# A mixture-of-experts block on one core: TensorE's second expert pack moves into the loop of the middle packs

### What does this kernel compute?

```python
weights = pg_top * pe_top
expert_ids = g_idx * EXPERTS_PER_GROUP + e_idx
combine = jnp.sum(jax.nn.one_hot(expert_ids, N_EXPERTS, dtype=f32) * weights[..., None], axis=1)
out = jnp.zeros((t, d), f32)
for e in range(N_EXPERTS):                       # w_gate, w_up: 1024 x 512, w_down: 512 x 1024
    a = jax.nn.silu(hf @ w_gate[e]) * (hf @ w_up[e])
    out = out + combine[:, e:e + 1] * (a @ w_down[e]).astype(f32)
```

### What does the change do?

The branch now stands after pack 0. Its first side, for large counts, holds pack 1 written out, the later rounds, and a copy of the loop and of pack 7. Its second side, the common path, waits for pack 1's gate units and then runs the loop from pack 1 on, followed by pack 7. So that pack 1 has the form of the loop, GpSimd copies its first 512 KB from the work tile to the ring place, and TensorE waits for that. The gain is loaded during pack 0, by ScalarE's queue once the copy is done, and spread right after pack 0. Runs of 8 or more filler matmuls become a loop of one matmul: three runs of 9 in pack 0, three of 8 in pack 7.

```diff
--- before.py
+++ after.py
@@ -256,6 +256,7 @@
         route_in = sem("route_in")
         ffn_in = sem("ffn_in")
         head_in = sem("head_in")
+        head_moved = sem("head_moved")
         fin_in = sem("fin_in")
         fin_psum = sem("fin_psum")
         fin_ready = sem("fin_ready")
@@ -679,6 +680,10 @@
             times_gain(LAST)
             norm_factor(1)
             route_weights()
+            pool.wait_ge(head_in, 16)
+            pool.wait_ge(expert_units, 1)
+            nc.gpsimd.tensor_copy(slots[slot_of(units_before(1))][0][:, 0:HEAD * FF],
+                                  head.rearrange("p k n -> p (k n)")).then_inc(head_moved, 1)
             for b in range(TB):
                 pool.wait_ge(meansq, 2 + TB + b)
                 nc.gpsimd.tensor_tensor(stat[:, 4 + b:5 + b], stat[:, 2 + b:3 + b], halfneg[:, 0:1], ALU.pow).then_inc(rstd, 1)
@@ -802,7 +807,8 @@
                     keep_weights(o, done, 2)
                 act.wait_ge(*gate_used)
                 nc.scalar.activation(silu, bank[0][:], ACT.Silu).then_inc(silu_ready[o], 1)
-                if o == 0 and done == OVER_AT:
+                if o == 0 and done == 1:
+                    act.wait_ge(head_moved, 1)
                     act.dma_start(g_fin[0:1, :], norm_final.unsqueeze(0)).then_inc(fin_in, 16)
                 act.wait_ge(actT_psum[o], done)
                 nc.scalar.activation(actT, bank[0][:].rearrange("p (c s) -> p c s", c=KF),
@@ -824,7 +830,7 @@
 
             for pk in range(OVER_AT):
                 expert_pack(0, pk + 1, gate_used(pk), routing=pk == 0)
-                if pk == 1:
+                if pk == 0:
                     for h in range(2):
                         act.wait_ge(fin_psum, h + 1)
                         nc.scalar.activation(g_fin[:, 512 * h:512 * h + 512], bank[h][:], ACT.Copy).then_inc(fin_ready, 1)
@@ -1295,7 +1301,11 @@
 
             def keep_clock(to, n):
 
-                for _ in range(n):
+                if n < 8:
+                    for _ in range(n):
+                        MM(bank[to][:, 0:P], ident[:], ident[:], start=True, stop=True)
+                    return
+                with pe.Fori(0, n) as _:
                     MM(bank[to][:, 0:P], ident[:], ident[:], start=True, stop=True)
 
 
@@ -1596,14 +1606,11 @@
                         MM(bank[4 + 2 * b + h][:], wselT[:, b, :], y_sb[:, 512 * h:512 * h + 512],
                            start=False, stop=True, skip_group_check=True)
 
-            def whole_gate_up(o, done, to, of_expert, first_rows=None):
+            def whole_gate_up(o, done, to, of_expert):
 
                 for k in range(KD):
                     for e in range(PACK):
-                        wt = of_expert[e][:, FF * k:FF * k + FF]
-                        if first_rows is not None and e == 0 and k < HEAD:
-                            wt = first_rows[:, k, :]
-                        ins = MM(bank[to][quarter(e), :], xT[:, k, quarter(e)], wt,
+                        ins = MM(bank[to][quarter(e), :], xT[:, k, quarter(e)], of_expert[e][:, FF * k:FF * k + FF],
                                  start=k == 0, stop=k == KD - 1)
                 ins.then_inc(up_psum[o], 1)
 
@@ -1619,7 +1626,7 @@
                 gather(o, (3, 4, 5, 6, 7))
                 pe.wait_ge(wselT_ready[o], done)
 
-            def whole_pack(o, done, units, loaded_of, first_rows=None):
+            def whole_pack(o, done, units, loaded_of):
 
 
                 tokens_in(o, done)
@@ -1627,7 +1634,7 @@
                 pe.wait_ge(xT_act[o], done * 2)
                 pe.wait_ge(xT_dve[o], done)
                 for i in range(2):
-                    whole_gate_up(o, done, i, loaded_of(i), first_rows if i == 0 else None)
+                    whole_gate_up(o, done, i, loaded_of(i))
                     pe.wait_ge(up_psum[o], done * 2 - 1 + i)
                     pe.sem_inc(units, PACK)
                 turn_act(o, done)
@@ -1772,18 +1779,28 @@
 
             pe.wait_ge(h2_ready, TB)
             first_pack()
-            pe.wait_ge(head_in, 16)
-            whole_pack(0, OVER_AT, expert_units, second_loaded, head)
             spread_gain()
+            pe.wait_ge(head_moved, 1)
+
+            def middle_packs(from_pack):
+                with pe.Fori(from_pack, PACKS - 1) as pk:
+                    whole_pack(0, pk + 1, expert_units, loaded_in_turn(pk))
+
             pe.wait_ge(most_ready, 1)
             most_r = pe.value_load(most[0:1, 0:1], min_val=0, max_val=T)
             with pe.If(most_r > SLOTS):
+                whole_pack(0, OVER_AT, expert_units, second_loaded)
                 over_experts()
                 pe.sem_inc(over_done, 1)
-            with pe.Fori(OVER_AT, PACKS - 1) as pk:
-                whole_pack(0, pk + 1, expert_units, loaded_in_turn(pk))
-            last_gate_up()
-            last_down()
+                middle_packs(OVER_AT)
+                last_gate_up()
+                last_down()
+            with pe.Else():
+                for v in range(units_before(1), units_before(1) + PACK):
+                    expert_loaded(v)
+                middle_packs(1)
+                last_gate_up()
+                last_down()
 
 
 def in_tiles(w, tiles, columns):
```

### What does the profiler show before the change?

The page is one execution under the profiler, slowest core; times in us unless marked ns, Lnnn a source line. Parts: engine busy times, 40 slices in busy tenths (PEclk is TensorE's granted clock), DMA queues, the critical chain, the costliest instruction groups (busy, mean ns, idle before and its releaser), DMA issues.

```text
span 690.0 us, 7699 instructions
## 1 busy us (share of the span) xinstructions
PE 542.4 (79%) x3319; PEld 329.4 (48%) x3319; DVE 207.0 (30%) x455; ACT 68.4 (10%) x142; POOL 43.8 (6%) x74
## 2 busy tenths in 40 slices
PE   8999999999999999897747473485567447359785
PEld 7888888888888655352232140141123114014252
DVE  4898996969623133010000010010000001000002
ACT  3010000001111122110010000010000001001002
POOL 6000211111200012000000000000000000000000
PEclk9999999999999999999879797798789789778998
DMA  8970903364269959999999999999999999999994
GB/s 335 421 323 0 362 5 122 123 245 153 91 269 429 368 225 395 459 430 427 430 435 442 434 433 426 429 426 437 445 433 437 433 426 429 429 445 431 408 425 204
DMA packets 11262, 241.80 MB, mean 350 GB/s; under 512 B 1505, under 2 KB 1633, under 8 KB 3938
## 3 DMA queue, kind: packets, MB, share of 16 engines
q1 hardware_dynamic: 10800, 239.83, 82.4%
q10 hardware_dynamic: 434, 1.58, 0.6%
HBM read 240.35 MB, written 1.05 MB: 350 GB/s over the span
## 4 chain that ended last, share of the span: by engine, by line
PE 50%; DMA 48%; DVE 1%; issue 0%; ACT 0%; SPq 0%; POOL 0%; PEldq 0%; DVEq 0%
DMA all_slots<-in_middle 40%; PE bank L1310 28%; PE bank L1614 7%; DMA all_slots<-in_last_third 6%; PE bank L1455 4%; PE bank L1322 2%; PE bank L1657 2%; PE bank L1679 1%; PE bank L1299 1%; DMA all_slots<-in_mix 1%; PE bank L1416 1%; PE bank L1428 1%; PE bank L1726 1%; PE bank L1475 0%; PE bank L1532 0%
## 5 line engine op out<-in xcount | busy, mean ns | idle before, releaser
L1310 PE MATMUL bank<-all_slots 128*128 128x256 f32 x896 | 195.9, 380 | 0.0
L1310 PEld LDWEIGHTS bank<-all_slots 128*128 128x128 f32 x896 | 169.5, 190 | 25.7 <-issue 1.3
L1606 PE MATMUL bank<-all_slots,work_region 128*32 128x512 f32 x764 | 101.5, 689 | 59.1 <-DMA all_slots<-in_middle 57.6
L1614 PE MATMUL bank<-all_slots,work_region 128*32 128x512 f32 x384 | 51.0, 692 | 48.4 <-DMA all_slots<-in_middle 48.4
L1606 PEld LDWEIGHTS bank<-all_slots,work_region 128*32 128x32 f32 x764 | 27.1, 124 | 128.5 <-issue 65.5
L1221 DVE TENSOR_TENSOR work_region<-work_region,bank 128x512 f32<-128x512 f32 x8 | 8.2, 1030 | 192.0 <-PE bank L1606 158.1
L1614 PEld LDWEIGHTS bank<-all_slots,work_region 128*32 128x32 f32 x384 | 13.0, 127 | 82.5 <-DMA all_slots<-in_middle 43.3
L1226 DVE COPY work_region<-bank 128x512 f32<-128x512 f32 x7 | 4.8, 691 | 119.8 <-PE bank L1614 104.2
L1567 PE MATMUL bank<-work_region,h_region 128*128 128x128 f32 x224 | 29.5, 289 | 8.0 <-issue 8.0
L1567 PEld LDWEIGHTS bank<-work_region,h_region 128*128 128x128 f32 x224 | 28.7, 205 | 11.7 <-issue 11.7
L1455 PE MATMUL bank<-all_slots,work_region 128*128 128x512 f32 (+2 forms) x80 | 29.2, 512 | 0.0
(11 more groups left out here) (235 smaller groups left out, 430.4 us busy)
## 6 DMA issues: line engine op xcount, KB each, us to landing
all_slots<-in_mix SPq DMA_DIRECT2D x16, 2048.0 KB, 9.7
all_slots<-in_first SPq DMA_DIRECT2D x10, 2048.0 KB, 14.9
all_slots<-in_middle SPq DMA_DIRECT2D x1, 4096.0 KB, 16.6
all_slots<-in_last_slices SPq DMA_DIRECT2D x1, 4096.0 KB, 39.4
all_slots<-in_last_slices SPq DMA_DIRECT2D x2, 2048.0 KB, 46.1
all_slots<-in_last_left SPq DMA_DIRECT2D x2, 2048.0 KB, 38.1
all_slots<-in_mix SPq DMA_DIRECT2D x4, 512.0 KB, 6.8
all_slots<-in_first SPq DMA_DIRECT2D x2, 1024.0 KB, 9.3
```

The source lines that it names most:

```text
L1310: ins = MM(dst, w[:, k, n * P:(n + 1) * P], rhs[:, k, :], start=k == 0, stop=k == kn - 1)
L1606: ins = MM(bank[to][quarter(e), :], xT[:, k, quarter(e)], wt, start=k == 0, stop=k == KD - 1)
L1614: ins = MM(bank[2 + h][quarter(e), :], actT[:, c, quarter(e)], of_expert[e][:, D * c + 512 * h:D * c + 512 * h + 512], start=c == 0, stop= ...
```

### How fast was the old version?

| what | value |
| --- | --- |
| time, median of 3 runs | 690.94 us (690.81 to 691.41) |
| the profiled execution's own time | 692.08 us |
| its span | 690.0 us |
| TensorE busy with matmuls | 542.4 us, 79% |
| VectorE, ScalarE, GpSimd busy | 207.0, 68.4, 43.8 us |
| DMA, mean over the span | 350 GB/s, 241.80 MB |
| DMA busy share by 40ths of the span | 8970903364269959999999999999999999999994 |
| the chain that ended last | PE 50%, DMA 48% |
| of it, DMA of the middle packs' weights | 40% |
| mean granted clock of TensorE | 0.916 |

### What was expected?

The prediction took the weight transfers on the full DMA engines to bound the kernel, with late ring places and filler loops letting the queue run dry. It summed 691 + 2.5 us to a likeliest 693.5 us, range 690.3 to 699.0.

### What happened to the run time?

About level: a run takes 0.26% more time than it did.

The changed kernel takes 693.58 us (median of 10 runs, 692.91 to 694.87) against 692.04 us before (10 runs, 690.81 to 692.47; the first three of them gave the 690.94 us above). The ratio is 1.0026, 95% interval 1.0017 to 1.0035: slower by 1.2 to 2.4 us.

What follows compares the result with a forecast made beforehand.

Steps and rivals of the forecast that it cites:

- The weight stream sets the end: From 300 to 676 us weight transfers bound the kernel; TensorE matters only if late ring places let the queue run empty.
- The stretch of gain, branch and loop entry: Its 9.94 us move between pack 0 and pack 1; pack 1's gather starts at about 313.6 us, not 303.64.
- the 14.41 assumed: Time in us from gather to the end of gate in the loop's pack, applied to pack 1: places free at 328.0.
- The slack of 3.1 us: From pack 1's gate places free (328.0) to its down weights landing (331.1), less a transfer's start-up.
- the filler loops: In pack 0, 27 trips losing 0.1 to 0.3 us each end it 2.7 to 8.1 us later; queue dry 0 to 5 us.
- This rival: Trips hidden behind running matmuls, pack 1's gate places free before 331.1: time stays at 691.0 us; chance of same 0.37.
- Three loops of 8 in pack 7: Lose 0.8 to 2.4 us each against 0.28 us idle before the third columns, mostly absorbed by waits for landings.
- Nothing is taken off the chain: The change removes nothing from the chain of waits, since pack 1's written-out code cost it no wait.
- the sum of 2.5 us: The net loss forecast for the whole kernel, added to the 691 us before.

Runs made afterwards that it cites:

- 33 fillers: Kernel before with a loop of 33 filler matmuls added between pack 0 and pack 1: 692.23 us, ratio 0.9999 (0.9991 to 1.0008).
- 53 fillers: Kernel before with a loop of 53 filler matmuls added between pack 0 and pack 1: 697.06 us, ratio 1.0072 (1.0059 to 1.0085).
- the second profile of the changed kernel: The changed kernel, unaltered, run again in the second group beside the kernel before: 693.55 us, ratio 1.0017 (1.0006 to 1.0029).

### Why was the prediction right?

The main cause of the slower time: TensorE frees the ring places of pack 1's gate weights 12.9 us later (328.51 against 315.60 us), and the queue of weight transfers, full until then, runs out of work on about half of the DMA engines. By the packet records the 16 engines stand idle for 39% of the microsecond from 329 to 330 us, and the stream behind stays 1.4 us late (the 200th megabyte is through at 585.52 against 584.14 us). Lateness alone is enough. The kernel before with nothing added but 41 filler matmuls between pack 0 and pack 1 freed the places at 328.58 and took 693.91 us, a ratio of 1.0025 (1.0014 to 1.0036); the changed kernel on the same chip gave 1.0017 (1.0006 to 1.0029). Lateness is also needed. With the whole new form of the program kept and only the spreading of the gain moved to behind the loop, the places were free at 324.50 and the ratio was 0.9991 (0.9982 to 1.0000).

Point by point:

- *The weight stream sets the end, so the question is whether TensorE frees a place too late.* Right. With 33 fillers TensorE was 9.9 us later and the time stayed at 0.9999 of before.
- *The stretch of gain, branch and loop entry moves from behind pack 1, where transfers are queued up, to in front of it, and pack 1's gate places come free at 328.0 us.* Right, measured 328.51. The stretch grew from 9.94 to 11.03 us, and from gather to the end of gate took 13.62 us in place of the 14.41 assumed.
- *The slack of 3.1 us, to the landing of the last queued transfer at 331.1 and less a start-up that got no size, is used up by the filler loops, which make pack 0 end 2.7 to 8.1 us later.* This is the step that failed, in both of its halves.
  - The loops in pack 0 took 2.27 us for 9 fillers, the same as written out, and pack 0's last matmuls began only 0.1 us later (300.26 against 300.13).
  - The slack was nearly nothing without them. With the places freed at 332.70 the loss was 5.02 us, at 328.58 it was 1.86 us, and at 328.51 in the changed kernel 1.54 us. With one microsecond lost for each microsecond late, each puts the last moment without loss at about 327 (327.7, 326.7 and 327.0), some 4 us ahead of that landing. So the changed kernel was 1 to 2 us too late with no help from the loops.
  - Those 4 us are mostly not start-up. The landing at 331.1 is that of the last of sixteen parts; in the kernel before the DMA engines finished their parts one after another from 328.27 to 330.65 us, and in the changed kernel those that were done stood idle. With 53 fillers, where the queue ran empty, the start-up from issue to first packet was 0.97 us, and the issue stood 0.14 us behind the end of the gate matmuls. An estimate from these three numbers is that the places had to be free at 327.2 us (328.27 less 0.97 and 0.14).
- *If the trips are hidden and the places come free before 331.1, the time stays at 691.0 us.* This rival's condition came true and its time did not, for the same reason.
- *Three loops of 8 in pack 7 lose 0.8 to 2.4 us each, mostly absorbed.* One did lose 1.2 us (3.21 against 2.02 us), the other two nothing (2.05 us before and after), and TensorE still waited 0.78 us for the third columns. With the fillers written out the kernel took 693.2 us, 1.0008 (0.9997 to 1.0020), with the same late places and a hole of the same kind; this neither shows nor excludes a few tenths of a microsecond for the loops.
- *Nothing is taken off the chain.* Not contradicted: with the places free in time, the ratio of 0.9991 (0.9982 to 1.0000) leaves at most 1.2 us for a gain from the new form.

That the forecast of 693.5 us lies so near the measured 693.58 is luck in part. The loops were priced too high and the slack was taken too long, so that the two errors offset each other in the sum of 2.5 us, against 1.54 measured. And the time before, 690.94 us in three runs, was 692.04 in ten.

What stays open: in the profiled execution, one of the longest, 0.93 us more arise between pack 6's down weights and the third columns. Of the sixteen parts of the third columns' transfer, fifteen had landed by 676.94 us and the last one landed at 679.18; in the kernel before all had landed by 676.46. So one DMA engine was behind the others there, as it was in the second profile of the changed kernel (679.28) and with 41 fillers (678.64), and why is not known. The medians moved less than that trace, and no run was made for it.

### What carries over to other kernels?

Where a stream of transfers sets the time, a stall of another engine is priced by how much is queued at that moment: the same stretch of some 10 us was free behind pack 1 and cost 1.5 us in front of it. Work out when each buffer has to come free for the queue to stay full. Count to the moment when the first DMA engine has nothing left, not to the landing of the whole transfer, and take off the start-up of the next one; here the two together were 4 us. Put branches, register reads and one-off work where the queue is deepest. A few microseconds of one-off work moved out of the tight place can be the whole difference.

### What did the runs show of the hardware?

- A loop of one filler matmul has two prices. Written out, or in a short loop right behind other matmuls, a filler takes 0.25 us (2.27 us for 9). The last 20 trips of a long loop took 0.388 us each (17.79 us for 53 against 10.03 for 33). The one short loop that stands behind a wait of TensorE took 3.21 us for 8, or 0.40 each. That TensorE's sequencer is ahead in the first case and issues trip by trip in the others fits these numbers; no run isolated it.
- The branch stretch shrinks when matmuls run beside it. From the last adding matmul to the next gather it took 10.96 us with the gain's spreading between them (303.93 to 314.89) and 5.01 us without (304.46 to 309.47), though spreading and its copies by ScalarE end 2.55 us after that matmul (303.93 to 306.48). Counted from the end of those copies the stretch is 8.40 us; counted without them from the start of the adding matmuls it is 8.68 us (300.79 to 309.47). That the sequencer gets through it while these matmuls run fits; no run isolated it. The Trainium skill, page "Runtime: NRT & Kernel Launch", section "Instruction fetch mechanics", says that a taken branch to a target outside the fetched window has to wait for a fetch. The trace fits this in so far as the queue that loads instructions moved one packet of 16 KB in this stretch, and the gather came 1.92 us behind its end (311.92 to 312.97, then 314.89); without the spreading it came 1.91 us behind (306.49 to 307.56, then 309.47). For which engine it was loaded, and what the register read took, no row shows.
- After that idle time TensorE's granted clock was 0.59 on average from 310 to 320 us, so for most of it at the lower of its two levels (1.2 of 2.4 GHz), and the first eight gather instructions took 2.07 us where they took 1.05 before.
- A transfer does not end on all 16 DMA engines at once, and the next one needs a head start. In the run with 53 fillers the engines finished their parts of one 8 MB transfer over 2.7 us (327.55 to 330.25). The next, issued at 332.84 us, moved its first packet at 333.81, and its last engine began at 334.66. All but one of its first packets took 2.6 to 3.2 us, where the same size took 2.42 us in the full stream.
